# Input stage: norm sums between the second eight modulation tiles, later constants, early split of the first q weights

## What was changed

The sums of squares, one product each, stand ahead of each of the eight shift tiles; the columns of the scale row are made after all sixteen tiles. The other square constants and 128 columns of the mask (instead of all 1280) are issued by ScalarE after the copies of the shift row, and their wait moves to the end of the projection stage. The high and low parts of the first two q weight tiles are made by ScalarE after those copies and by VectorE behind the scaled tiles of x, instead of in the loop over steps.

```diff
-        def split_chain(name, *jobs, before=None):
+        def split_chain(name, *jobs, before=None, early=False):
...
-                    if s >= 2 or not before:
+                    if s >= 2 or not (before or early):
                         high_of_weights(act, s)
...
-                    if s >= 2 or not before:
+                    if s >= 2 or not (before or early):
                         low_of_weights(dve, s)
...
-        def ada_rows(pe, bank):
+        def ada_rows(pe, bank, between=lambda k: None):
 
             for k in range(8):
+                between(k)
                 w, g = next_chunk(pe), k % 4 * 32
...
         def first_tensor(pe):
+            def square_sum(i):
+                pe.wait_ge(squared, i + 1)
+                mm = nc.tensor.matmul(PS[:, 5, :], mat("ones"), sq[:, i, :], start=i == 0, stop=i == KT - 1)
+                if i == KT - 1:
+                    mm.then_inc(summed, 1)
+
             pe.wait_ge(c_ready, 1)
             pe.wait_ge(zeroed, 4)
             ada_rows(pe, 0)
             pe.wait_ge(mats_in, 16)
-            for i in range(KT):
-                pe.wait_ge(squared, i + 1)
-                mm = nc.tensor.matmul(PS[:, 5, :], mat("ones"), sq[:, i, :], start=i == 0, stop=i == KT - 1)
-            mm.then_inc(summed, 1)
+            ada_rows(pe, 2, between=square_sum)
             pe.wait_ge(rows_taken, 2)
             ada_cols(lambda n: aux[:, n * P:(n + 1) * P], 4, 0).then_inc(cols_made, 1)
-            ada_rows(pe, 2)
             pe.wait_ge(rows_taken, 4)
             ada_cols(lambda n: aux[:, D + n * P:D + (n + 1) * P], 6, 0).then_inc(cols_made, 1)
...
-            act.dma_start(squares[:, n_early:], A["squares"][:, n_early:]).then_inc(rest_in, 16)
-            act.dma_start(late[:, :], A["late"]).then_inc(rest_in, 16)
...
                 nc.scalar.copy(aux[:, D + half * T:D + (half + 1) * T], PS[:, 2 + half, :]).then_inc(rows_taken, 1)
+            qkv["high_of_weights"](act, 0)
+            qkv["high_of_weights"](act, 1)
+            act.dma_start(squares[:, n_early:], A["squares"][:, n_early:]).then_inc(rest_in, 16)
+            act.dma_start(late[:, 0:P], A["late"][:, 0:P]).then_inc(rest_in, 16)
             act.wait_ge(mod_taken, 3)
-            act.wait_ge(rest_in, 32)
...
                                                op0=ALU.mult, op1=ALU.mult).then_inc(scaled, 1)
+            qkv["low_of_weights"](dve, 0)
             dve.wait_ge(cols_made, 2)
             nc.vector.tensor_tensor(mod[:, 0:8], PS[:, 6, 0:8], b_ada[:, 0:8], ALU.add).then_inc(mod_taken, 1)
+            qkv["low_of_weights"](dve, 1)
...
+        constants = {"tensor": lambda pe: None, "vector": lambda dve: None, "scalar": lambda act: act.wait_ge(rest_in, 32)}
+        run_stage(norm_in, qkv, constants)
```

More of the change, by code:

```diff
@@ L461, in vector @@
                     take_all(dve, len(jobs) - 1)
-            return {"tensor": tensor, "vector": vector, "scalar": scalar,
+            return {"tensor": tensor, "vector": vector, "scalar": scalar, "high_of_weights": high_of_weights, "low_of_weights": low_of_weights,
                     "inputs_split": lambda eng: (eng.wait_ge(xh_made, len(steps)), eng.wait_ge(xl_made, len(steps))),
@@ L712, in program @@
         v_tok = v[:, :, :].rearrange("p a b -> p (a b)").rearrange("p (b c) -> p b c", b=NB)
[L713 to L716, removed]
+        qkv = split_chain("qkv",
+                          dict(k_tiles=8, rhs=rows(h), ready=shift, by="act", take=lambda e, n, b: nc.scalar.mul(q[:, n, :], b, HD ** -0.5)),
+                          dict(k_tiles=8, rhs=rows(h), by="act", take=copy_act(rows(k_))),
+                          dict(k_tiles=8, rhs=rows(h), by="act", tokens=True, take=copy_act(lambda n: v_tok[:, n // 2, n % 2 * T:(n % 2 + 1) * T])),
+                          early=True)
+        constants = {"tensor": lambda pe: None, "vector": lambda dve: None, "scalar": lambda act: act.wait_ge(rest_in, 32)}
+        run_stage(norm_in, qkv, constants)
         restore("k")
```

## The program it belongs to

```python
c_act = jax.nn.silu(c)
mod = c_act @ w_ada[layer] + b_ada[layer]
shift, scale, gate = jnp.split(mod, 3, axis=-1)
h = rms_norm(x, norm_in_gain[layer]) * (1.0 + scale[:, None, :]) + shift[:, None, :]
proj = h @ w_in[layer]
q, k, v, z_attn, xbc, dt_raw, z_ssm = jnp.split(proj, splits, axis=-1)
# ... attention, state-space scan, output product, final norm, second and third block
```

## Baseline

| what | before |
|---|---|
| median of three runs (lowest, highest) | 2378.79 us (2376.78, 2380.32) |
| the profiled execution's own time | 2377.06 us |
| its span | 2375.2 us |
| TensorE (PE) busy | 2179.8 us, 92% |
| VectorE (DVE) busy | 1295.5 us, 55% |
| ScalarE (ACT) busy | 769.1 us, 32% |
| DMA rate from 10 to 20 us and from 20 to 30 us | 417 and 410 GB/s |
| the two loads of constants issued before silu(c) | 896 KB and 640 KB |

### Its profile

The page is one execution under the profiler, slowest core; times in us unless marked ns, Lnnn a source line. Parts: engine busy times, 40 slices in busy tenths (PEclk is TensorE's granted clock), DMA queues, the critical chain, the costliest instruction groups (busy, mean ns, idle before and its releaser), DMA issues. The chain is left out here.

```text
span 2375.2 us, 36913 instructions
## 1 busy us (share of the span) xinstructions
PE 2179.8 (92%) x16050; PEld 1662.4 (70%) x16050; DVE 1295.5 (55%) x1837; ACT 769.1 (32%) x1111; POOL 281.4 (12%) x188
## 2 busy tenths in 40 slices
PE   7998989999989948999898999899967989999898
PEld 3885767887758618999365888787524666888785
DVE  2335756665454575554436767534396546676434
ACT  2434643443234420000224222222245624222223
POOL 0000003334300071110310000000005300000000
PEclk9998999999989968999979999999888999999999
DMA  7322002212313200000111333232210021333231
GB/s 272 96 94 79 1 18 81 72 54 80 96 58 98 74 0 4 4 4 4 32 53 47 96 97 98 81 97 87 96 60 1 1 71 54 97 98 98 80 97 45
DMA packets 46850, 158.81 MB, mean 67 GB/s; under 512 B 5232, under 2 KB 7280, under 8 KB 46688
## 3 DMA queue, kind: packets, MB, share of 16 engines
q1 hardware_dynamic: 44832, 150.84, 19.8%
q10 hardware_dynamic: 1856, 5.60, 0.7%
HBM read 154.28 MB, written 2.14 MB: 66 GB/s over the span
## 5 line engine op out<-in xcount | busy, mean ns | idle before, releaser
L949 PE MATMUL banks<-up_x_high,up_w_high 128*128 128x512 f32 x672 | 262.6, 391 | 3.9 <-DVE up_w_low L920 3.9
L950 PE MATMUL banks<-up_x_low,up_w_high 128*128 128x512 f32 x672 | 262.8, 391 | 0.0
L951 PE MATMUL banks<-up_x_high,up_w_low 128*128 128x512 f32 x672 | 262.8, 391 | 0.0
L920 DVE TENSOR_TENSOR up_w_low<-weight_ring,up_w_high 128x1024 fp32r<-128x1024 f32 x88 | 107.7, 1226 | 131.0 <-ACT up_w_high L915 131.0
L1401 POOL TENSOR_TENSOR hproj_w_low<-weight_ring,hproj_w_high 128x1024 fp32r<-128x1024 f32 x43 | 106.0, 2466 | 510.6 <-ACT hproj_w_high L1209 510.6
L915 ACT CAST up_w_high<-weight_ring 128x1024 fp32r<-128x1024 f32 x88 | 92.1, 1049 | 202.8 <-PE banks L951 174.4
L320 PE MATMUL banks<-down_x_high,down_w_high 128*128 128x512 f32 x352 | 139.6, 397 | 13.1 <-DVE down_x_low L359 13.1
L949 PEld LDWEIGHTS banks<-up_x_high,up_w_high 128*128 128x128 f32 x672 | 127.0, 189 | 31.3 <-issue 4.7
L951 PEld LDWEIGHTS banks<-up_x_high,up_w_low 128*128 128x128 f32 x672 | 127.0, 189 | 26.3
L950 PEld LDWEIGHTS banks<-up_x_low,up_w_high 128*128 128x128 f32 x672 | 126.7, 189 | 26.5
L357 DVE TENSOR_TENSOR down_w_low<-weight_ring,down_w_high 128x1024 fp32r<-128x1024 f32 x44 | 53.9, 1225 | 156.0 <-ACT down_w_high L341 156.0
(11 more groups left out here) (467 smaller groups left out, 4851.6 us busy)
## 6 DMA issues: line engine op xcount, KB each, us to landing
weight_ring<-in_up SPq DMA_DIRECT2D x88, 512.0 KB, 3.6
weight_ring<-in_down SPq DMA_DIRECT2D x44, 512.0 KB, 3.6
weight_ring<-in_w_ada SPq DMA_DIRECT2D x24, 512.0 KB, 6.0
weight_ring<-in_w_rkv SPq DMA_DIRECT2D x24, 512.0 KB, 3.4
weight_ring<-in_w_in SPq DMA_DIRECT2D x20, 512.0 KB, 3.4
weight_ring<-in_w_out SPq DMA_DIRECT2D x16, 512.0 KB, 3.4
weight_ring<-in_w_q SPq DMA_DIRECT2D x8, 512.0 KB, 5.7
weight_ring<-in_w_k SPq DMA_DIRECT2D x8, 512.0 KB, 3.3
```

The costliest lines, as they stand in the source:

```text
L920: nc.vector.tensor_tensor(w_low[:, n % 2, :], ring[:, i % RING, :], w_high[:, n % 2, :].bitcast(f32), ALU.subtract).then_inc(wl_made, 1)
L949: nc.tensor.matmul(PS[:, n % 4, :], high, x_high[:, k, :], start=k == 0, stop=False)
L950: nc.tensor.matmul(PS[:, n % 4, :], high, x_low[:, k, :], start=False, stop=False)
L951: mm = nc.tensor.matmul(PS[:, n % 4, :], low, x_high[:, k, :], start=False, stop=k == 7)
```

## A guess before measuring

DMA at about 410 GB/s bounds the first 25 us, then TensorE's order; a 3 us gain, 21 us of tiles and a 13.7 us chain put q products near 57.1, some 7.8 us later: 2386.4 us, 8 in 10 between 2382 and 2390.

## Timing with the edit

The edit hardly moved the run time (+0.38%).

| | before | after |
|---|---|---|
| median (10 runs each) | 2377.18 us | 2385.64 us |
| lowest, highest | 2367.78, 2382.04 | 2381.49, 2389.59 |
| profiled execution: own time, span | 2377.06, 2375.2 us | 2383.72, 2381.9 us |

The kernel became slower: the ratio of after to before is 1.0038, 95% interval 1.0026 to 1.0050. The totals of the page hardly show why: TensorE's busy time rose by 5.2 us and the other engines' did not. This is the head of the page of after.

A forecast was written before the change was run, and what follows sets the result against it.

The forecast's parts named there:

- Gain at the start: Loads of the first eight tiles: 1,536 KB of constants no longer compete; at most 3.8 us, counted as 3 us.
- The tiles in series: Second eight tiles on TensorE: a sum between every two fills all partitions, so they run in series, 21 us.
- The length of a round: Sum plus tile on TensorE: 0.89 + 1.75 us, eight times; sixteenth tile ends near 43.4 us, against 42.8 before.
- VectorE's chain behind the tiles: Sixteenth tile to first q product: columns, scale, root, scalings, low weights, shift, split in line, 13.7 us; products near 57.1.
- The second gain: Stretch before the q products: early weight cast, 1.11 us left out of the 3.43, already counted in the 13.7 us.
- What holds the chain up: Behind the sixteenth tile: scale columns come late, so root (2.23 us) and scalings (5.39 us) no longer run while tiles are awaited.
- From there to the end: First q product to kernel end: TensorE nearly always busy, so the shift of some 7.8 us carries to the end.

## Afterwards

### Why the prediction was right in direction and time, and which step was short

The prediction gave 2386.4 us, between 2382 and 2390, slower; the median was 2385.64 us.

**Main cause: the new order of work on TensorE, which puts both the sums of squares and the scale columns behind work that used to follow them.** With the late constants and the early weight split kept and only the order put back, the first q product started at 45.16 instead of 58.37 us and the kernel took 2371.9 us, less than the 2377.63 us of the kernel before. The order costs 13.2 us at that point; the other parts give 4.15 us back. Of these, 3.41 lie at the start and 0.86 between the last tile and the first q product, where the weights are now split beforehand (0.12 are lost again between the two). The difference, 13.21 - 4.15, is the 9.06 us by which the first q product moved, from 49.31 to 58.37 us.

**Gain at the start.** The prediction took 3 us (at most 3.8) for 1,536 KB of constants that no longer compete with the first eight tiles. Measured: the first sum began at 22.01 instead of 25.32 us, 3.31 us; with the constants loaded early again it began at 25.29 us. Right.

**The tiles in series.** The prediction held that a sum, which fills all partitions, set between every two tiles of different partition groups, ends the overlap in which six tiles took 3.61 us. Right: no two tiles overlapped in the changed kernel, and with the sums moved to a block the six took 3.61 us again.

**The length of a round: this term was too small.** The prediction put 0.89 us for a sum and 1.75 for a tile, 2.64 a round, and so the end of the sixteenth tile at 43.4 us. Measured: 1.05 us from a sum to the tile behind it, 1.81 from a tile to the next sum, 2.86 a round, and the end at 44.91 us. That is 0.22 us a round more, 1.8 us in eight, of which the earlier start gave 0.3 back. The 0.89 came from sums in a row and holds only there: with a tile behind it a sum took 0.16 us more. The 1.75 was low by 0.06, and a row of the kernel before already showed 1.81, from the start of a tile that ran alone to that of the first sum (23.51 to 25.32 us). Six tiles in a row, four partition groups and then two, took 3.61 us, 1.80 for each of the two sets, and a tile behind a sum took no more than such a set. The Trainium skill, "TensorEngine Tiling (Array Packing)", Key Properties, says that changing the tiling mode (not just the tile) drains TensorE. The trace is in line with it at the turn from a sum to a tile, by those 0.16 us a round; the turn back showed no added time (1.81 against 1.80 us), and no run isolates a drain.

**VectorE's chain behind the tiles.** The prediction added columns, scale, root, scalings, low weights, shift and split to 13.7 us; 13.46 were measured, and the same 13.46 with the sums in a block and the columns late. Right. The second gain that it counted here, the early split of the weights, is next to nothing in this line: 1.11 us of waiting for their cast go, and 1.13 us of low weights now stand ahead of the shift. Before, the root's refinement and the scalings ran from 34.5 to 42.2 us, while TensorE was still busy with and waiting for the tiles; now they run from 47.3 to 54.9 us, while TensorE, from 48.6 us on, waits.

**What holds the chain up.** The prediction spoke of the scale columns alone, and left out that the root waits for the last sum, which now stands ahead of the last tile. The runs showed two conditions: VectorE needs the scale columns and the root. With the columns early and the sums between the tiles it waited for the root instead, and the first q product came at 58.05 us, hardly a gain. With the sums in a block and the columns late it waited for the columns, 53.19 us. Only both together freed it, 45.16 us. Counted from there, the late columns alone cost 8.03 us and the sums between the tiles alone 12.89, nearly all of the 13.21. So a late part whose repair alone gains 0.3 us can cost 8 by itself.

**From there to the end.** The prediction carried its delay to the end nearly unchanged: 7.8 us at the first q product, 7.6 in the time (2386.4 against 2378.79). The delay measured was 9.06 us at the first q product, and the granted clock stayed at half for 5.25 instead of 3.98 us, so that the last product of the projection came 9.7 us later. That the longer wait made the half clock last is not shown: with the constants early the wait was 9.56 us and products started every 0.43 us for 3.55 us, with the columns early 6.54 and 6.06. The Trainium skill, "TensorE: Matmul & The Clock Gate", section "What's actually happening", says that the throttled clock is the default state and that activity lifts it; the trace agrees in that the q products began at 0.50 after 9.72 us without work and ran at 1.00 from 64 us on. The median moved by 8.46 us. The other stages vary by some us from one execution to the next: from the start of the first to the start of the last down-projection product it is 818.1 us in the profiled execution before and 815.5 after, with the same code. So the 0.8 us between the forecast and the median is no proof of the terms; the times of the trace are. That it is so small is luck in part: the delay was 0.9 us too small, and the 2378.79 us to which it was added lay 1.6 us above the median of ten runs of the same kernel, 2377.18.

### What to carry to other kernels

An operation that is moved into "free" slots between others is paid for by what depends on its last part: look up who waits for the last sum, not how much idle time the slots hold. Products that overlap in different partition groups can lose that overlap to a product over all partitions set between them: six tiles took 3.61 us in a row here, and 1.81 us each between sums. Where a step waits for two inputs, put both back before judging either: the columns alone gave 0.3 us here, the sums alone 5.2, both 13.2.

### What was not expected of the hardware

In the kernel with the sums in a block and the late columns, TensorE's last two shift tiles took 4.78 us, against 3.11 us for the same eight products in the kernel with the sums in a block and the columns early. The granted clock fell to 0.50 (1.2 GHz) under them, after 2.35 us of waiting for a load; in the other kernel the wait was 2.12 us and the clock stayed at 1.00. The fall came with 1.7 us of lost time in one traced execution; what made the difference between these two kernels the runs do not show.
